# A decoder step with prompt attention from the short blocks to the long ones, and its masks made inside the attention

**Profiler page.** The page is one execution under the profiler, slowest core; times in us unless marked ns, Lnnn a source line. Parts: engine busy times, 40 slices in busy tenths (PEclk is TensorE's granted clock), DMA queues, the critical chain, the costliest instruction groups (busy, mean ns, idle before and its releaser), DMA issues.

```text
span 2737.8 us, 42508 instructions
## 1 busy us (share of the span) xinstructions
PE 2592.4 (95%) x16993; PEld 2363.6 (86%) x16993; DVE 1532.2 (56%) x3027; ACT 667.7 (24%) x1520; POOL 543.0 (20%) x526
## 2 busy tenths in 40 slices
PE   8989999999999979998898789999999999999996
PEld 8989999999998737897676667768999999999995
DVE  5544465446542187797778866326563555355533
ACT  1110122012201265661221156402220121012102
POOL 5220233023301011110000022313330233023300
PEclk9999999999999999999999899999999999999998
DMA  7455246524652112320010022004464346434631
GB/s 186 123 142 140 74 125 174 137 74 124 176 135 63 47 43 86 108 78 1 2 32 1 2 63 60 21 8 117 124 177 116 89 128 176 117 89 128 176 101 48
DMA packets 456067, 260.63 MB, mean 95 GB/s; under 512 B 21672, under 2 KB 448792, under 8 KB 455872
## 3 DMA queue, kind: packets, MB, share of 16 engines
q1 hardware_dynamic: 448432, 237.43, 33.1%
q0 software_dynamic: 7440, 20.49, 2.7%
HBM read 251.07 MB, written 6.81 MB: 94 GB/s over the span
## 4 chain that ended last, share of the span: by engine, by line
PE 80%; DVE 13%; issue 4%; ACT 2%; DMA 1%; SPq 1%; DVEq 0%; ACTq 0%
PE ps L1656 33%; PE ps L1722 20%; PE ps L518 8%; PE ps L523 5%; PE ps L848 4%; PE ps L583 2%; PE ps L642 1%; PE ps L739 1%; DVE down_weights L1108 1%; PE ps L713 1%; PE ps L574 1%; DVE aux L1280 1%; PE ps L726 1%; DMA weight_ring<-ffn_wu 1%; DVE weight_ring L1365 1%
## 5 line engine op out<-in xcount | busy, mean ns | idle before, releaser
L1656 PE MATMUL ps<-aux,big 128*128 128x172 f32 x2112 | 333.5, 311 | 14.7 <-ACT big L1854 14.6
L2031 DVE TENSOR_TENSOR weight_ring<-ps,big 128x172 f32<-128x172 f32 x396 | 123.8, 331 | 386.5 <-ACT big L1854 350.7
L1656 PE MATMUL ps<-acts,weight_ring 128*128 128x172 f32 x2112 | 323.3, 311 | 11.4 <-DMA weight_ring<-ffn_wg 6.6
L1656 PEld LDWEIGHTS ps<-aux,big 128*128 128x128 f32 x2112 | 315.8, 191 | 19.9 <-ACT big L1854 17.9
L1656 PE MATMUL ps<-weight_ring 128*128 128x172 f32 x2112 | 329.5, 309 | 0.0
L1656 PEld LDWEIGHTS ps<-acts,weight_ring 128*128 128x128 f32 x2112 | 314.4, 192 | 13.1 <-DMA weight_ring<-ffn_wg 6.9
L1656 PEld LDWEIGHTS ps<-weight_ring 128*128 128x128 f32 x2112 | 313.8, 190 | 0.0
L1722 PE MATMUL ps<-big 128*128 128x172 f32 x1584 | 238.8, 309 | 0.0
L1722 PEld LDWEIGHTS ps<-big 128*128 128x128 f32 x1584 | 233.1, 190 | 0.0
L518 PE MATMUL ps<-acts,weight_ring 128*128 128x344 f32 x768 | 231.3, 457 | 0.0
L2183 POOL TENSOR_TENSOR big<-weight_ring 128x512 f32<-128x512 f32 x66 | 83.6, 1267 | 667.7 <-PE ps L1656 620.7
(11 more groups left out here) (331 smaller groups left out, 3696.8 us busy)
## 6 DMA issues: line engine op xcount, KB each, us to landing
weight_ring<-ffn_wg SPq DMA_DIRECT2D x132, 512.0 KB, 5.3
weight_ring<-ffn_wu SPq DMA_DIRECT2D x132, 512.0 KB, 7.0
down_weights<-ffn_wd SPq DMA_DIRECT2D x24, 1408.0 KB, 11.7
weight_ring<-ffn_wd SPq DMA_DIRECT2D x24, 1408.0 KB, 9.8
weight_ring<-w_in SPq DMA_DIRECT2D x9, 1024.0 KB, 5.3
weight_ring<-w_in SPq DMA_DIRECT2D x8, 512.0 KB, 5.4
weight_ring<-w_out SPq DMA_DIRECT2D x4, 1024.0 KB, 6.1
out_y_prompt<-weight_ring SPq DMA_DIRECT2D x8, 512.0 KB, 2.6
```

The costliest lines, as they stand in the source:

```text
L1656: last = M(PS[:, 3 * m + bank, 0:QW], lhs[:, i, :], rhs[:, i, :], start=begin and i == 0, stop=end and i == KH - 1, skip_group_check=True)
L2031: V.tensor_tensor((CG, CU)[m][:, (out, i)[m], :], PS[:, 3 * m + bank, 0:QW], ST[:, m, part, :], ALU.add)\
```

**Old kernel.**

| | us |
|---|---|
| time, median of 3 runs | 2738.99 (2737.57 to 2739.33) |
| time of the profiled execution | 2739.62 |
| its span in the profile | 2737.8 |
| PE busy | 2592.4 (95%) |
| DVE busy | 1532.2 (56%) |
| ACT busy | 667.7 (24%) |
| POOL busy | 543.0 (20%) |

**Computes.**

```python
def attend_block(args):                      # one block of 128 queries
    q_b, qi_b, w_b, start = args
    pos = start + jnp.arange(qbs)
    valid = key_pos[None, :] <= pos[:, None]
    score = indexer_scores(qi_b, w_b, ki, valid[None])
    _, idx = lax.top_k(score, n_sel)         # n_sel = 256 keys of each query
    flat = idx.reshape(B, qbs * n_sel)
    k_sel = gather_rows(k, flat).reshape(B, qbs, n_sel, N_KV_A, HEAD_DIM_A)
    v_sel = gather_rows(v, flat).reshape(B, qbs, n_sel, N_KV_A, HEAD_DIM_A)
    return sparse_attend(q_b, k_sel, v_sel, idx <= pos[None, :, None])
# 8 blocks; sparse_attend: softmax(q k^T / 8) v for 8 heads of 64, two kv heads
```

**Modification.** The blocks are attended in the order 1, 0, 2, 3, ..., 7. The first 32 steps are now the short ones, with four buffers of 512 columns, the last 32 the long ones with two of 1024; semaphore counts and the conditions of the buffers follow from that. The two calls of `keep_top` in the HGRN tiles 1 and 2 (the masks of blocks 7 and 6) are gone; instead all six masks are made in the attention, each two blocks ahead of its use, in the heads 4 and 5. The sample's state, its products and its rows come one block later, `outputs(3)` (the gated output of the last HGRN tile) after step 5 instead of step 1, and the load of one slab of w_out after the third state store instead of the second.

```diff
-            return [(b, h) for b in range(BLK - 1, -1, -1) for h in range(H)]
-        STEPS = steps()
-        SHORT = 4 * H
+        ORDER = (1, 0, 2, 3, 4, 5, 6, 7)
+        STEPS = [(b, h) for b in ORDER for h in range(H)]
+        LONG = 4 * H
         def probs(i):
-            at = 1024 * (i % 2) if i < SHORT else 512 * (i % 4)
+            at = 512 * (i % 4) if i < LONG else 1024 * (i % 2)
...
-            return i - 1 if i < SHORT else max(SHORT - 1 + i % 4 // 2, i - 3)
+            return i - 3 if i < LONG else i - 2 if i == LONG else i - 1
...
 # TensorE
             qk_pair(0)
+            qk_pair(1)
             for i in range(64):
                 turn_probs(i)
-                if i < SHORT - 2 and i % 2 == 0:
+                if i % 2 == 0 and i + 4 < LONG:
+                    qk_pair(i // 2 + 2)
+                elif i % 2 == 0 and LONG - 2 <= i < 62:
                     qk_pair(i // 2 + 1)
...
-                if i > SHORT:
+                if 2 <= i <= LONG:
                     pv(i - 2)
-                elif 0 < i < SHORT:
+                if i >= LONG:
                     pv(i - 1)
...
-                if 1 <= i // H <= 4 and i % H == 7:
-                    state_out(i // H - 1)
+                if 2 <= i // H <= 5 and i % H == 7:
+                    state_out(i // H - 2)
...
 # VectorE, HGRN tiles
                     sample_slot(t, lv, 1)
-                    if 0 < t < 3 and lv in (2, 3):
-                        keep_top(BLK - t, lv - 2)
 # VectorE, attention
             for i in range(64):
                 biggest(i)
-                if i == 1:
+                if i == 5:
                     outputs(3)
-                if i >= H and i % H == (2 if i < SHORT else 3):
+                if i >= H and i % H == (3 if i < LONG else 2):
                     normalise(i // H - 1)
-                if i % H in (4, 5) and STEPS[i][0] - 2 >= FIRST_TOPK:
-                    keep_top(STEPS[i][0] - 2, i % H - 4)
-                if 1 <= i // H <= 4 and i % H == 6:
-                    sample_state(i // H - 1)
+                if i % H in (4, 5) and i // H < 6:
+                    keep_top(ORDER[i // H + 2], i % H - 4)
+                if 2 <= i // H <= 5 and i % H == 6:
+                    sample_state(i // H - 2)
...
 # SyncE
                         sample_store(t)
-                        if t == 1:
+                        if t == 2:
                             mix(14)
```

More of the change, by code:

```diff
@@ L347, in build_decoder_step @@
         DEC_SLOTS = [(t, lv, e) for t in range(3) for lv in range(2, 8) for e in range(2) if lv < 7 or e == 0][:NBITS]
-        def steps():
-            return [(b, h) for b in range(BLK - 1, -1, -1) for h in range(H)]
-        STEPS = steps()
-        SHORT = 4 * H
+        ORDER = (1, 0, 2, 3, 4, 5, 6, 7)
+        STEPS = [(b, h) for b in ORDER for h in range(H)]
+        LONG = 4 * H
         def probs(i):
-            at = 1024 * (i % 2) if i < SHORT else 512 * (i % 4)
+            at = 512 * (i % 4) if i < LONG else 1024 * (i % 2)
             return TMP[:, at:at + P * (STEPS[i][0] + 1)]
         def probs_turned(i):
-            at = 2048 + (1024 * (i % 2) if i < SHORT else 512 * (i % 4))
+            at = 2048 + (512 * (i % 4) if i < LONG else 1024 * (i % 2))
             return TMP[:, at:at + P * (STEPS[i][0] + 1)]
         def buffer_free(i):
-            return i - 1 if i < SHORT else max(SHORT - 1 + i % 4 // 2, i - 3)
+            return i - 3 if i < LONG else i - 2 if i == LONG else i - 1
         NPASS = 8
@@ L706, in qk_pair @@
                 n = P * (b + 1)
-                if q:
-                    pe.wait_ge(at_sm, 2 * q if n > 512 or STEPS[2 * q - 1][0] > 3 else 2 * q - 2)
+                if 2 * q >= LONG:
+                    pe.wait_ge(at_sm, 2 * q)
+                elif q >= 2:
+                    pe.wait_ge(at_sm, 2 * q - 2)
                 for c in range(0, n, 512):
@@ L720, in turn_probs @@
                 pe.wait_ge(at_exp, i + 1)
-                if i > SHORT + 1:
+                if i >= LONG:
+                    pe.wait_ge(at_ptc, i)
+                elif i >= 2:
                     pe.wait_ge(at_ptc, i - 1)
-                elif i:
-                    pe.wait_ge(at_ptc, min(i, SHORT))
                 for j in range(b + 1):
-                    last = T(PS[:, j // 4 if i < SHORT else i % 2, P * (j % 4):P * (j % 4) + P],
+                    last = T(PS[:, i % 2 if i < LONG else j // 4, P * (j % 4):P * (j % 4) + P],
                              probs(i)[:, P * j:P * j + P], IDENT[:, :])
@@ L735, in pv @@
                     pe.wait_ge(otr_copied, bi - 1)
-                    pe.wait_ge(or2_ready, min(bi - 1, 4))
+                    if bi >= 3:
+                        pe.wait_ge(or2_ready, min(bi - 2, 4))
                 for j in range(b + 1):
@@ L748, in turn_gated @@
             def turn_gated(bi):
-                b = BLK - 1 - bi
+                b = ORDER[bi]
                 if bi < 7:
@@ L759, in state_out @@
                 pe.wait_ge(ds_prod, t + 1)
-                pe.wait_ge(otr_copied, t + 1)
-                M(PS[0:2, 2 + t % 2, :], HALF1[:, 0:P:64], T2, start=True, stop=True).then_inc(ds_mm, 1)
+                pe.wait_ge(otr_copied, t + 2)
+                M(PS[0:2, 2 + (t + 1) % 2, :], HALF1[:, 0:P:64], T2, start=True, stop=True).then_inc(ds_mm, 1)
             qk_pair(0)
+            qk_pair(1)
             for i in range(64):
                 turn_probs(i)
-                if i < SHORT - 2 and i % 2 == 0:
+                if i % 2 == 0 and i + 4 < LONG:
+                    qk_pair(i // 2 + 2)
+                elif i % 2 == 0 and LONG - 2 <= i < 62:
                     qk_pair(i // 2 + 1)
[L767 to L771, removed]
-                if i > SHORT:
+                if 2 <= i <= LONG:
                     pv(i - 2)
-                elif 0 < i < SHORT:
+                if i >= LONG:
                     pv(i - 1)
@@ L777, in pe_mixer @@
                     turn_out_rows(i // H - 1)
-                if i == 3:
+                if i == H:
                     pe.wait_ge(h_orow, 4)
@@ L781, in pe_mixer @@
                     turn_gated(i // H - 1)
-                if 1 <= i // H <= 4 and i % H == 7:
-                    state_out(i // H - 1)
-            pv(62)
+                if 2 <= i // H <= 5 and i % H == 7:
+                    state_out(i // H - 2)
             pv(63)
@@ L973, in copy @@
                 act.wait_ge(at_tr, i + 1)
-                if i >= 2:
+                if i >= 4:
                     act.wait_ge(at_pv, buffer_free(i))
-                src = PS[:, 0:2, :].rearrange("p u c -> p (u c)")[:, 0:n] if i < SHORT else PS[:, i % 2, 0:n]
+                src = PS[:, i % 2, 0:n] if i < LONG else PS[:, 0:2, :].rearrange("p u c -> p (u c)")[:, 0:n]
                 A(probs_turned(i), src, ACT.Copy).then_inc(at_ptc, 1)
             def out_rows(bi):
-                b = BLK - 1 - bi
+                b = ORDER[bi]
                 act.wait_ge(at_ott, bi + 1)
@@ L992, in state_rows @@
                     act.wait_ge(or_out, 16 * t)
-                A(OR2, PS[0:2, 2 + t % 2, :], ACT.Copy).then_inc(or2_ready, 1)
+                A(OR2, PS[0:2, 2 + (t + 1) % 2, :], ACT.Copy).then_inc(or2_ready, 1)
             expo(0)
+            expo(1)
             for i in range(64):
-                if i == SHORT - 1:
+                if i + 2 < LONG:
+                    expo(i + 2)
+                elif LONG - 1 <= i < 63:
                     expo(i + 1)
[L998 to L1002, removed]
                 copy(i)
-                if 2 <= i // H <= 5 and i % H == 0:
-                    state_rows(i // H - 2)
+                if 3 <= i // H <= 6 and i % H == 0:
+                    state_rows(i // H - 3)
                 if i >= H and i % H == 5:
@@ L1226, in keep_top @@
                     V.tensor_scalar(s, mb, 1.0, MASKED, ALU.subtract, ALU.mult).then_inc(masked, 1)
-                    dve.wait_ge(masked, BLK - b)
+                    dve.wait_ge(masked, b - FIRST_TOPK + 1)
                     return
-                if b == BLK - 1:
+                if b == FIRST_TOPK:
                     dve.wait_ge(unit_out, RQ_READY[1])
```

**Predicted.** The prediction took TensorE to bound the kernel wherever VectorE keeps up. It summed 2739 - 11 + 4 - 4 to about 2728 us and predicted 2729 us, range 2721 to 2739, with a chance of 0.68 for faster.

**Effect.** The edit cost 0.62% of the run time.

The changed kernel takes 2750.40 us (median of 7 runs, 2748.54 to 2762.99) beside 2737.57 us before (7 runs): the ratio is 1.0062 with a 95% interval of 1.0046 to 1.0078. It is slower, by about 13 us. The runs spread with the clock: the four shortest had a mean granted clock of 0.975, the three longest 0.968 to 0.971. The profiled execution took 2750.4 us, with a span of 2748.6 us.

A forecast was written before the change was run, and what follows sets the result against it.

The forecast's parts named there:

- The HGRN tiles win 11 us by losing two masks: Second and third HGRN tile: without masks they come near the first one, 8.0 + 4.0 us, of which 11 counted.
- The short blocks wait 3 to 5 us more: Attention, short blocks: masks of blocks 4 and 5 fall beside blocks 2 and 3, giving 3 to 5 us new waiting.
- The attention comes out even: Whole attention: 3 to 5 us of new waiting in short blocks, set against 4 us back.
- the slow start: Start of the attention: paid with shorter work, counted within the 4 us back.
- the bad case: Attention: short blocks become serial, TensorE's clock low for two or three blocks, 18 us lost; chance of slower 0.09.
- 4 us come back: Attention: TensorE's 6.2 us of waits for VectorE's maxima mostly fall in long blocks without masks; slow start on shorter work.
- The strongest way to the other side: Short blocks turn serial, masks, gated outputs and sample state on one engine: 18 us lost against 11 won, 2746 us.

**Why the prediction was wrong.**

The prediction was 2729 us and faster; measured were 2750.4 us, 0.6% slower. **The main cause:** VectorE makes six masks beside the first six blocks (1, 0, 2, 3, 4 and 5), and this work holds up the reductions that the attention's heads wait for. With all masks left out the attention of the same order takes 159.1 us; with them it takes 194.2, and 169.5 before the change. The same four masks (blocks 2 to 5), 18.7 us of VectorE work in either place, cost 6.1 us beside the long blocks 7 to 4 of the old order and 28.4 us beside the blocks 1, 0, 2 and 3 of the new one. So, from one profiled execution of each kernel, the 24.7 us lost in the attention are 22.3 us more for these four masks and 6.7 us for the two moved ones, less the 4.3 us by which the new order is shorter without any mask.

- *The HGRN tiles win 11 us by losing two masks.* Right, and 2.9 us too low: the attention begins 13.9 us earlier, 7.4 us from the second tile and 6.5 from the third. The first tile, which made no mask before either, was a good yardstick.
- *The short blocks wait 3 to 5 us more, since VectorE's work in block 2 comes to about 15 us where the block took 14.* This is the step that failed. For block 2 alone it was near: VectorE is busy for 14.1 us there and the block takes 17.7 us, 3.7 more than before. But the one block stood for all the short ones. The masks made beside blocks 1 and 0 were not counted, and block 3 went from 15.7 to 24.8 us. Together the blocks 1, 0, 2 and 3 take 46.6 us without masks and 70.4 with them: 23.8 us more. And the step balanced the sum of VectorE's work in a block against the block's length, where the work does not lie evenly: the normalising, both parts of the mask and the sample state stand between the reductions of the heads 3 to 7. In block 3 they keep VectorE from 1619.6 to 1632.6 us without a gap, with four reductions in it, while a step of that block takes 17.6 / 8 = 2.2 us without masks and the reductions may run three steps ahead. In block 0 VectorE is busy for only 8.7 of 14.4 us, and the block still takes 14.4 instead of 7.5. Cutting the same masks into six pieces between the heads, three of them ahead of the normalising, took the attention from 194.2 to 176.2 us, and the kernel to 2730.2 us.
- *The attention comes out even, with no term for TensorE's clock but the slow start; a low clock stood in the bad case only.* It is half of what the masks cost. The granted clock of the attention fell from 0.97 to 0.88, and in the six blocks with masks it was 0.51 to 0.89. Against the run without masks, 17.6 of the 35.1 us are idle time and 17.5 us are the same products taking longer. That the waits bring the clock down is seen by their order in time (a wait of 4.2 us in block 1, then a clock of 0.51 through block 0); no run held the clock up while keeping the waits. In the Trainium skill, the page "TensorE: Matmul & The Clock Gate", section "HAM oscillation — how this bites in real kernels", tells of a kernel in which a wait for DMA after each short piece of TensorE work makes the next piece start at the half rate. Here the waits are for VectorE; the trace agrees at the wait of 4.2 us, with four value products at 0.56 us before it and 0.95 us behind it, and only in part in block 3, where eight of them still took 1.00 us after the first wait, of 2.2 us, and 1.76 us after the third. Waits are not the whole of it: with the masks in six pieces the clock was 0.50 for the first 23.7 us of the attention with hardly a wait.
- *4 us come back, since the waits for VectorE's maxima mostly fall in long blocks, and the slow start falls on shorter work.* Wrong, and a number near 4 that turned up is luck. All 6.2 us of these waits did lie in the blocks 7 to 4 before. After the change the blocks 6 and 7 have none, but blocks 4 and 5 still make masks and wait 5.8 us, and the short blocks add 6.1: 11.9 us in all. With no masks in either order the new one takes 159.1 us and the old one 163.4, but its four long blocks take 112.5 us against 107.7; what it gains, it gains in the short ones (46.6 against 55.7, each with the start or the end of the attention in it). The start, which does fall on shorter steps, runs at a clock of 0.74.
- *The strongest way to the other side was short blocks that become serial, at 2746 us.* This came nearest, with a chance of 0.09 given to a slower kernel; its price was set at 18 us and is 24.7, for blocks 4 and 5 wait as well (28.5 and 30.3 us, against 22.7 and 24.8 without masks): there the reductions run one step ahead only.

Two rivals are out. It is not the two moved masks: with these back in the HGRN tiles and all else as changed, the attention still took 187.5 us, 18 more than before, and the kernel 2756.9 us, 20 more than before. And it is not the order as such: without masks the new order is not behind the old one (2715.9 and 2720.1 us, two runs each, too close to put one ahead).

What stays open: whether the six pieces help by being short or by standing ahead of the normalising, where VectorE was idle; what the gated output of the last HGRN tile adds, which the change puts into block 1 and which takes 2.8 of the 5.1 us between two reductions there, where TensorE waits 4.2 us (0.6 us without masks); why the clock stays at 0.50 through the first two blocks with the masks in pieces (of the 17.1 us that these still cost, 11.2 are longer products and 5.9 idle time); and whether the masks would be hidden if those of the late blocks were made beside blocks 4 to 6 alone. No run tried these.

**What to carry to other kernels.**

Side work on an engine that feeds another is not judged by the sum of busy times in a stage. Look for its longest stretch without the feeding instruction, and hold that against the lead in time (steps of lead times the length of a step). Put such work beside long steps: the same four masks cost 6.1 us beside the long blocks and 28.4 us beside the short ones. Where it must stand beside short steps, cut it into pieces between the feeding instructions and into places where the engine is idle: that gave 18.0 us back here. When an order of work is turned round, ask again for every piece of side work what it now lies beside, and count the time that TensorE's products take at a lower clock beside the waits: here it was as much again.

**What was not expected of the hardware.**

- The granted clock stayed at the lower level although TensorE was nearly always busy. With each mask cut into six pieces it was 0.50, the 1.2 GHz level, for 23.7 us from the start of the attention on, with TensorE busy 11.69 of 12.40 and 11.16 of 11.26 us. Without masks, block 1 ran at 0.66 and block 0 at 1.00, with TensorE busy only 6.03 of 7.54 us. In both, a wait of 3.9 us stood before the first logits; the traces do not show why one came up and the other did not.
- The instruction that the profile names for a wait can stand in for another. TensorE's wait of 4.2 us is put down to ScalarE's copy of step i, whose data were there at 1573.2 us. The copy stood in ScalarE's queue behind the exponential of step i + 2, which waited for VectorE's late maximum, and began 4.7 us after the copy before it had ended. TensorE needed that exponential too; it ended 0.4 us before the copy did.
